# Group weights of the dilated attention, made once for all prompt blocks

**Profile.** One profiled execution on the slowest core, in us unless ns is written; L12 is line 12 of the kernel. 1 busy time (PEld: TensorE's weight loads), 2 busy tenths in 40 slices (PEclk: granted clock), 3 DMA queues, 4 the chain that ended last, 5 costly groups with the idle time before them and its releaser, 6 DMA issues. The chain is left out here.

```text
span 2725.3 us, 39068 instructions
## 1 busy us (share of the span) xinstructions
PE 2580.9 (95%) x16101; PEld 2513.9 (92%) x16101; DVE 944.7 (35%) x1921; ACT 448.4 (16%) x948; POOL 845.4 (31%) x250
## 2 busy tenths in 40 slices
PE   7999999999997999999988895789999999999997
PEld 6999999999997999989988892789999999999997
DVE  5322222222246134422225431546522222222226
ACT  4100000000031000133433431112200000000003
POOL 3333333333313423321233313041333333333330
PEclk9999999999998999999999996889999999999999
DMA  3111111111102523524333338540011111111101
GB/s 146 62 35 43 46 46 46 46 46 46 46 16 85 168 75 113 137 77 119 112 134 132 121 122 330 194 149 16 33 62 35 43 46 46 46 46 46 39 7 66
DMA packets 102912, 219.72 MB, mean 81 GB/s; under 512 B 30788, under 2 KB 81404, under 8 KB 87836
## 3 DMA queue, kind: packets, MB, share of 16 engines
q1 hardware_dynamic: 61544, 188.80, 20.2%
q10 hardware_dynamic: 41268, 29.50, 3.5%
HBM read 172.38 MB, written 45.89 MB: 80 GB/s over the span
## 5 line engine op out<-in xcount | busy, mean ns | idle before, releaser
L846 PE MATMUL ps<-h_hi,whi 128*128 128x384 f32 (+1 forms) x3072 | 1018.0, 331 | 11.9 <-DVE h_lo L1727 11.9
L847 PE MATMUL ps<-h_lo,whi 128*128 128x384 f32 (+1 forms) x3072 | 1008.5, 328 | 0.0
L848 PE MATMUL ps<-h_hi,wlo 128*128 128x384 f32 (+1 forms) x3072 | 1008.3, 328 | 0.0
L732 POOL TENSOR_TENSOR whi<-raw,con 128x2048 fp32r<-128x2048 f32 x98 | 353.5, 3608 | 1637.4 <-PEq L829 1436.7
L846 PEld LDWEIGHTS ps<-h_hi,whi 128*128 128x128 f32 x3072 | 580.0, 189 | 16.6 <-issue 10.6
L847 PEld LDWEIGHTS ps<-h_lo,whi 128*128 128x128 f32 x3072 | 579.9, 189 | 0.7 <-issue 0.2
L848 PEld LDWEIGHTS ps<-h_hi,wlo 128*128 128x128 f32 x3072 | 579.4, 189 | 0.0
L734 POOL TENSOR_TENSOR wlo<-raw,whi 128x2048 fp32r<-128x2048 f32 x98 | 452.5, 4618 | 7.7
L798 PE MATMUL ps<-act_hi,whi 128*128 128x384 f32 (+1 forms) x1056 | 346.1, 328 | 9.8 <-DVE x L1747 7.8
L1747 DVE SCALAR_TENSOR_TENSOR x<-ps,x 128x384 f32<-128x384 f32 (+1 forms) x528 | 281.6, 535 | 201.4 <-PE ps L800 199.8
L1756 DVE TENSOR_TENSOR ps<-silu,ps 128x384 f32<-128x384 f32 x132 | 71.3, 540 | 792.6 <-PE ps L848 561.6
(11 more groups left out here) (226 smaller groups left out, 2107.7 us busy)
## 6 DMA issues: line engine op xcount, KB each, us to landing
raw<-stream SPq DMA_DIRECT2D x99, 1024.0 KB, 4.8
vc<-vc_in SPq DMA_DIRECT2D x8, 1170.0 KB, 16.9
kc<-kc_in SPq DMA_DIRECT2D x8, 1152.0 KB, 10.2
zgate<-stage ACTq DMA_DIRECT2D x16, 384.0 KB, 2.4
sgate<-zgate SPq DMA_DIRECT2D x16, 384.0 KB, 3.3
zqko<-stage ACTq DMA_DIRECT2D x12, 384.0 KB, 2.7
oc<-o_att SPq DMA_DIRECT2D x8, 396.0 KB, 3.1
va_out<-sva ACTq DMA_DIRECT2D x24, 130.0 KB, 1.8
```

The source lines that it names most:

```text
L732: pool.tensor_tensor(hi, raw[:, j, :], con[:, C_ONES:C_ONES + 1].to_broadcast([P, SLAB]), ALU.mult).then_inc(hi_split, 1)
L846: pe.matmul(out, w_hi, h_hi[:, k, a:a + w], start=(k == 0), stop=False)
L847: pe.matmul(out, w_hi, h_lo[:, k, a:a + w], start=False, stop=False)
L848: mm = pe.matmul(out, w_lo, h_hi[:, k, a:a + w], start=False, stop=(k == KT - 1))
```

**Starting point.**

- time of the profiled execution: 2727.34 us
- its span: 2725.3 us
- TensorE busy: 2580.9 us (95%)
- VectorE busy: 944.7 us (35%)
- GpSimd busy: 845.4 us (31%)
- ScalarE busy: 448.4 us (16%)
- mean granted TensorE clock: 0.974

**Reference program.**

```python
A_GROUPS = ((128, 1), (512, 4), (2048, 16))
...
    mx = jnp.max(s, axis=-1, keepdims=True)
    e = jnp.exp(s - mx)
    den = jnp.sum(e, axis=-1, keepdims=True)
    o = jnp.einsum('znhqk,znkhd->znhqd', e / den, vb.astype(F32))
    lse = (mx + jnp.log(den))[..., 0]
...
    wts = jax.nn.softmax(jnp.stack(lses), axis=0)
    y_a = jnp.einsum('gbsh,gbshd->bshd', wts, jnp.stack(outs)).reshape(B, S, A_OUT_WIDTH).astype(dt)
```

**Patch.** Denominators and maxima of all units are kept in a tile `md`, go to a DRAM tensor `o_norm` of their own in six stores after the last unit, and come back in token order in one load, `mdl`. VectorE makes the weights of all eight blocks from it in two steps, with one exponential of ScalarE between; they hold the reciprocal of the sum. A block is then one product and two sums on GpSimd. The blocks' slots move, and the copy into `yT` stands behind the slot's first VectorE operation.

```diff
-COMBINE_AT = [LSTM_SLOT + 2 + 5 * n for n in range(NBLK)]
+COMBINE_AT = [LSTM_SLOT + t for t in (5, 10, 14, 17, 21, 25, 30, 34)]
...
-    o_att = dram("o_att", (SEQ, G, H, HD + 2))
+    o_att = dram("o_att", (SEQ, G, H, HD))
+    o_norm = dram("o_norm", (SEQ, G, H, 2))
...
+        md = put_md("md", [P, G, NBLK, H, 2])
...
+        mdl = put("mdl", [P, NBLK, G, H, 2])
...
-                if m == COMBINE_AT[0] - 3:
+                if m == LSTM_SLOT - 3:
+                    sp.wait_ge(o_ready, NU)
+                    norms = o_norm.rearrange("t g h e -> t g (h e)")
+                    src = md[:].rearrange("p g n h e -> p g n (h e)")
+                    sp.dma_start(norms[:, 0].rearrange("(n p) e -> p n e", p=P), src[:, 0]).then_inc(md_stored, 16)
+                    turned_ = norms[:, 1].rearrange("(q p r) e -> r p q e", p=P, r=4)
+                    for r in range(4):
+                        sp.dma_start(turned_[r], src[:, 1, 2 * r:2 * r + 2]).then_inc(md_stored, 16)
+                    sp.dma_start(norms[:, 2].rearrange("(i u) e -> i u e", u=8), src[:, 2]).then_inc(md_stored, 16)
+                if m == LSTM_SLOT - 2:
+                    sp.wait_ge(md_stored, 16 * 6)
+                    sp.dma_start(mdl[:].rearrange("p n g h e -> p n (g h e)"),
+                                 o_norm.rearrange("(n p) g h e -> p n (g h e)", p=P)).then_inc(md_in, 16)
                     for s in range(2):
                         sp.wait_ge(o_stored[s], 16 * len(UNITS[s::2]))
                     load_block(0)
...
             def combine(n):
 
-                pool.wait_ge(oce_ready, n + 1)
-                for g in range(G):
-                    last = pool.tensor_tensor(oc[:, g, :, 0:HD + 1], oc[:, g, :, 0:HD + 1],
-                                              ocw[:, g, :].unsqueeze(2).to_broadcast([P, H, HD + 1]), ALU.mult)
-                last.then_inc(oc_ready, 1)
-                pool.wait_ge(oc_ready, 3 * n + 1)
-                for g in range(1, G):
-                    pool.tensor_tensor(oc[:, 0, :, 0:HD + 1], oc[:, 0, :, 0:HD + 1], oc[:, g, :, 0:HD + 1],
-                                       ALU.add).then_inc(oc_ready, 1)
-                    pool.wait_ge(oc_ready, 3 * n + 1 + g)
-                pool.wait_ge(oc_read, n + 1)
+                pool.wait_ge(c_in, 16 * (n + 1))
+                pool.wait_ge(ocw_ready, 1)
+                pool.tensor_tensor(oc[:], oc[:], ocw[:, n].unsqueeze(3).to_broadcast([P, G, H, HD]), ALU.mult).then_inc(oc_scaled, 1)
+                pool.wait_ge(oc_scaled, n + 1)
+                pool.tensor_tensor(oc[:, 0], oc[:, 0], oc[:, 1], ALU.add).then_inc(oc_ready, 1)
+                pool.wait_ge(oc_ready, n + 1)
                 if n > 0:
                     pool.wait_ge(yt_full, n)
-                pool.tensor_tensor(yat[:], oc[:, 0, :, 0:HD], ocm[:].unsqueeze(2).to_broadcast([P, H, HD]),
-                                   ALU.mult).then_inc(ya_ready, 1)
+                pool.tensor_tensor(yat[:], oc[:, 0], oc[:, 2], ALU.add).then_inc(ya_ready, 1)
...
-            order += [(COMBINE_AT[n] - 1.5, None, n) for n in range(NBLK)]
+            order += [(COMBINE_AT[n] - 2.5, None, n) for n in range(NBLK)]
...
-                for at_ in (n + 1, n + 2):
-                    if n % 2 == 0 and at_ in COMBINE_AT:
-                        group_exps(COMBINE_AT.index(at_))
+                if n == LSTM_SLOT + 2:
+                    group_exps()
...
                 if h < H and i <= 8:
                     weights(h, i)
+                    if t + LSTM_SLOT in COMBINE_AT:
+                        c_out(COMBINE_AT.index(t + LSTM_SLOT))
...
-            def group_weights(n):
-
-                dve.wait_ge(c_in, 16 * (n + 1))
...
-            def group_sums(n):
-
-                dve.wait_ge(oc_ready, 3 * n + 3)
-                dve.reciprocal(ocm[:], oc[:, 0, :, HD]).then_inc(oc_read, 1)
+            def group_weights():
+
+                dve.wait_ge(md_in, 16)
+                nmax = mdl[:, :, :, :, 1]
+                link(dve.tensor_tensor(ocm[:], nmax[:, :, 0], nmax[:, :, 1], ALU.min))
+                link(dve.tensor_tensor(ocm[:], ocm[:], nmax[:, :, 2], ALU.min))
+                dve.tensor_tensor(ocw[:], ocm[:].unsqueeze(2).to_broadcast([P, NBLK, G, H]), nmax,
+                                  ALU.subtract).then_inc(ocm_ready, 1)
+
+            def group_scales():
+
+                dve.wait_ge(oce_ready, 1)
+                den = mdl[:, :, :, :, 0]
+                link(dve.tensor_tensor(den, den, ocw[:], ALU.mult))
+                link(dve.tensor_tensor(ocm[:], den[:, :, 0], den[:, :, 1], ALU.add))
+                link(dve.tensor_tensor(ocm[:], ocm[:], den[:, :, 2], ALU.add))
+                link(dve.reciprocal(ocm[:], ocm[:]))
+                dve.tensor_tensor(ocw[:], ocw[:], ocm[:].unsqueeze(2).to_broadcast([P, NBLK, G, H]),
+                                  ALU.mult).then_inc(ocw_ready, 1)
...
-                dve.tensor_copy(ao[:, u % 2, 0:nh, 0:HD + 1], ps[:, 7, 0:nh * (HD + 1)].rearrange("p (h e) -> p h e", h=nh))
+                g, blk, h0 = UNITS[u][0:3]
+                av_ = ps[:, 7, 0:4 * (HD + 1)].rearrange("p (h e) -> p h e", h=H)
+                dve.tensor_copy(ao[:, u % 2, 0:nh, :], av_[:, 0:nh, 0:HD])
+                dve.tensor_copy(md[:, g, blk, h0:h0 + nh, 0], av_[:, 0:nh, HD])
...
-                if n in COMBINE_AT:
-                    c_out(COMBINE_AT.index(n))
-                if n + 3 in COMBINE_AT:
-                    group_weights(COMBINE_AT.index(n + 3))
-                if n + 1 in COMBINE_AT:
-                    group_sums(COMBINE_AT.index(n + 1))
+                if n == LSTM_SLOT + 1:
+                    group_weights()
+                if n == LSTM_SLOT + 3:
+                    group_scales()
```

More of the change, by code:

```diff
@@ L225, in program @@
         mcol = put("mcol", [32, 1])
+        put_md = overlay(ACTS + 15808)
+        md = put_md("md", [P, G, NBLK, H, 2])
         amf = put("amf", [P, 384])
@@ L247, in program @@
         put = overlay(TEMP + 6144)
-        oc = put("oc", [P, G, H, HD + 2])
+        oc = put("oc", [P, G, H, HD])
         yat = put("yat", [P, H, HD])
         yT = put("yT", [P, 2, P])
-        ocw = put("ocw", [P, G, H])
-        ocm = put("ocm", [P, H])
+        ocw = put("ocw", [P, NBLK, G, H])
+        ocm = put("ocm", [P, NBLK, H])
+        put = overlay(TEMP + 6144 + 3072)
+        mdl = put("mdl", [P, NBLK, G, H, 2])
         put = overlay(TEMP + 11904)
@@ L276, in program @@
         ap_ = put("ap_", [P, 2, 512])
-        ao = put("ao", [P, 2, H, HD + 2])
+        ao = put("ao", [P, 2, H, HD])
         amx = put("amx", [P, 4, 4])
@@ L389, in program @@
         oc_ready = sem("oc_ready")
+        md_stored = sem("md_stored")
+        md_in = sem("md_in")
+        oc_scaled = sem("oc_scaled")
+        oce_ready = sem("oce_ready")
         ocm_ready = sem("ocm_ready")
-        oce_ready = sem("oce_ready")
         ocw_ready = sem("ocw_ready")
@@ L1516, in att_copy, with group_exps @@
                 act.activation(apt[u % 2][:], ps[:, 6, :], ACT.Copy).then_inc(pt_ready, 1)
-            def group_exps(n):
-                act.wait_ge(ocw_ready, n + 1)
+            def group_exps():
+                act.wait_ge(ocm_ready, 1)
                 act.activation(ocw[:], ocw[:], ACT.Exp).then_inc(oce_ready, 1)
@@ L2141, in att_out @@
                     dve.wait_ge(o_stored[u % 2], 16 * (u // 2))
-                dve.tensor_copy(ao[:, u % 2, 0:nh, 0:HD + 1], ps[:, 7, 0:nh * (HD + 1)].rearrange("p (h e) -> p h e", h=nh))
+                g, blk, h0 = UNITS[u][0:3]
+                av_ = ps[:, 7, 0:4 * (HD + 1)].rearrange("p (h e) -> p h e", h=H)
+                dve.tensor_copy(ao[:, u % 2, 0:nh, :], av_[:, 0:nh, 0:HD])
+                dve.tensor_copy(md[:, g, blk, h0:h0 + nh, 0], av_[:, 0:nh, HD])
                 mx = amx[:, u % 4, 0:nh] if nh == 2 else amx[:, u % 4, :].rearrange("p (r i) -> p i r", r=2)
-                out = ao[:, u % 2, 0:nh, HD + 1]
+                out = md[:, g, blk, h0:h0 + nh, 1]
                 dve.tensor_copy(out if nh == 2 else out.rearrange("p (i r) -> p i r", r=2), mx).then_inc(o_ready, 1)
```

**Forecast.** TensorE's in-order queue was taken to bound the stretch from 1375 to 1640 us, so its waits count. The sum 22.6 - 2 - 3 + 2 = about 19.5 us saved gave 2705 us, range 2696 to 2717.

**After the run.** New time over old: 0.9884, so faster.

The changed kernel takes 2694.68 us, the median of 4 runs (2692.34 to 2697.31), the kernel before 2725.6 us (4 runs, 2722.04 to 2730.26): a ratio of 0.9884, with a 95% interval of 0.9870 to 0.9899. The gain is 30.9 us.

A forecast was written before the change was run, and what follows sets the result against it.

The forecast's parts named there:

- The path: From 1375 to 1640 us every wait of in-order TensorE lengthens the kernel; GpSimd's lighter block work is worth little.
- The extra copy of an attention unit: In the attention, VectorE's extra copy per unit is hidden, as TensorE is busy without a gap (25.00 of 25.00 us).
- The first block's wait: TensorE's 7.6 us wait for key weights, through ScalarE to VectorE's 13.2 us wait for a load; 3 us left.
- The price of small pieces: Norms' stores, some 3,072 pieces, take 10.7 us of issue, from 3.57 us per 1,024; norms back near 1409 us.
- The copy of `yT`: Copies of yT cost TensorE 9.1 us, standing last in a slot where VectorE has much else to do.
- What stays of the waits: Of TensorE's waits for yT (9.1 us) and yat (5.9 us), about 2 us was expected to stay.
- The clock: TensorE's clock fell to 0.59 behind the long wait; the shorter waits should give back some 2 us.

**Why the prediction was too small.**

The main cause of the gain of 30.9 us (2725.6 to 2694.68 us): TensorE's three kinds of waits in the mLSTM slots (for the key weights, for the copy into `yT`, for the product `yat`) were 22.6 us long before, 3.9 us of waits are there after, and with them went most of the half-rate clock behind the long ones, an estimated 6.8 us before and 1.0 after. Together that is 24.5 us of the 25.5 us by which the stretch from the first mLSTM chunk to the last became shorter (233.1 to 207.6 us). Making the weights at once is one way to it, not the cause itself: with the old work block by block, but the first load early, the copy into `yT` early and the block's steps one slot ahead, the kernel took 2698.99 us against 2726.63 us.

- *The path.* The prediction said that only TensorE's waits count in this stretch and that GpSimd's lighter block is worth little. That was right. GpSimd's work on the eight blocks fell from 31.0 us (14.2 + 11.9 + 4.9) to 23.6 us (11.8 + 5.9 + 5.9), and the kernel with all the old instructions and better places got 27.6 us of gain. The extra copy of an attention unit was hidden, as foreseen: from the first to the last mask product of the attention TensorE took 213.4 us before and after.
- *The first block's wait.* The prediction traced 7.6 us of TensorE through ScalarE and VectorE to a late load, and left 3 us for the norms' way to DRAM and back. With that load alone moved ahead, the kernel took 2716.62 us, 10.0 us less than the 2726.63 us beside it, so the chain was read rightly; the changed kernel keeps 1.0 us of it, not 3.
- *The price of small pieces.* The prediction took 3.57 us on SyncE's queue as the price of a load of `v` in some 1,024 pieces, made 10.7 us of it for the norms' stores, and put the norms' return near 1409 us. That was a misreading: the load of 1,024 pieces took 0.46 us, and the 3.57 us belong to the load of 64 pieces right behind it. The stores did not go by pieces either: two of 1,024 took 0.59 and 0.57 us, four of 256 each 3.43, 2.01, 0.56 and 0.47 us. That all six together, 7.8 us, come near 10.7 is luck. VectorE went on at 1402.77 us; 2.5 of these some 6 us are the earlier start of the whole stretch. The sum of the forecast holds this step only as the 3 us left for the first wait, of which 1.0 us was measured.
- *The copy of `yT`.* The prediction said that it came late because VectorE has much else to do in that slot. The place was right, the reason wrong. VectorE was held: in both slots with a wait one operation on `vex`, a product in SBUF just ahead of the copy, took 4.64 and 4.66 us instead of 0.271, until GpSimd's split of a weight slab ended. With the copy moved alone, `vex` was still held (4.69 us), the wait was gone, and the kernel took 2711.9 us, against 2726.63 us. With the copy put back last in its slot in the changed kernel, `vex` was hardly held any more (0.845 us at most) and the time was 2696.18 us.
- *What stays of the waits.* It was said that 2 us of the waits for `yT` and `yat` would stay. None did, but VectorE was held at another place, which cost a new wait of 2.9 us. In sum 18.7 us of waits went, with 17.6 forecast; that these are so near is luck, as 1.0 us stayed of the first wait instead of 3, none of the others instead of 2, and the 2.9 us were not foreseen.
- *The clock.* This is the step that failed, the term of the sum that was mis-sized: 2 us were counted back, from the one stretch behind the first wait, and an estimated 5.8 us came. The two waits for `yT`, 4.9 and 4.2 us long, had trails of their own (granted clock 0.53 and 0.50), worth an estimated 5.2 us of the 6.8. The kernel with only the copy moved shows it: its chunks became 13.0 us shorter where 9.1 us of waits had gone and 0.9 us had come, and behind the first wait's trail no stretch was below full clock.
- *Outside the stretch.* The sum held nothing here. TensorE's waits for `oT`, the output of the last head, fell from 3.8 to 2.3 us, and they are 2.3 us too with the copy moved alone. The sum of what is named (3.8 of clock, 1.1 of waits, 1.5 of `oT`, 1.0 of the stretch unaccounted for) is 7.4 of the 11.4 us that were missing from the forecast. The other 4.0 us lie ahead of and behind the stretch: the first product of the attention starts 2.6 us earlier in the trace after, where nothing on TensorE had been changed, and in the four other kernels it starts between 1143.3 and 1145.3 us. From the first product of the sample tokens' attention to the end, where all six kernels do the same work, the time is 1.7 us shorter after, and the four other kernels lie up to 3.3 us apart. How much of these 4 us belongs to the change stays open.

**What to carry to other kernels.**

When an in-order engine sets the time, price a wait as its length plus the trail at half clock behind it, and look for that trail behind every long wait, not only the longest: here it was an estimated 6.8 us on 22.6. Ask of a late operation whether its engine was working or held; the median and the maximum of one instruction's rows tell it (0.271 and 4.655 us), and here moving one operation ahead of the held one was enough. Before taking a queue's row as a price, find out from the program and the sizes which transfer it is. Before rebuilding a computation to get rid of its waits, try to move its load, its last copy and its steps: 27.6 of the 30.9 us were to be had that way.

**What the runs showed of the hardware that was not expected.**

- An operation of VectorE on SBUF that meets a GpSimd operation can take until that one ends: 4.655 us for one on 64x129 elements (0.271 us in the median) beside a GpSimd operation of 4.55 us, 3.32 us for one on 64x1 (0.15 us in the median) beside one of 3.60 us. The hold seems to go the other way too: a GpSimd split took 6.52 us where its like before took 4.59, with 2.18 us of VectorE's work in its time. VectorE's operations that read PSUM ran beside a split at their usual 0.29 to 0.35 us.
- Waits of 4.2 and 4.9 us left TensorE at a granted clock of 0.50 and 0.53 in the 5 us stretch in which they ended, and below full clock in the next; six waits for `yat` of at most 1.5 us left no mark. The trail is not fixed by the length of the wait: with the first load moved ahead the wait of 4.2 us left 0.76 instead of 0.50.
- The time of a transfer in SyncE's queue did not follow its number of pieces: 0.46 us for a load of 1,024 pieces of 516 bytes and 3.57 us for one of 64 right behind it; 0.57 to 0.59 us for a store of 1,024 pieces of 32 bytes, and 0.47 to 3.43 us for stores of 256.
